# The query's decay term of three attention pairs: added by VectorE as a column, in place of a TensorE product

### What is the reference?

```python
log_f = jax.nn.log_sigmoid(f_g.astype(jnp.float32) + b_f.astype(jnp.float32))
decay = jnp.cumsum(log_f, axis=1).transpose(0, 2, 1)
...
        sc = jnp.einsum('bhqd,bhkd->bhqk', qc, k).astype(jnp.float32) * scale
        if decay is not None:
            dq = lax.dynamic_slice_in_dim(decay, q_start, Q_BLOCK, axis=2)
            sc = sc + dq[..., None] - decay[:, :, None, :]
        sc = jnp.where(k_pos[None, :] <= q_pos[:, None], sc, NEG_INF)
        p = jax.nn.softmax(sc, axis=-1).astype(v.dtype)
        return jnp.einsum('bhqk,bhkd->bhqd', p, v)
```

### What was edited?

The product that adds the query's running sum is left out for each head and query tile. In each of the two layers two small transposes on PE turn the six rows of running sums into columns in a free part of bank 7, and VectorE copies these 12 columns to SBUF. VectorE then adds the column of its head and the mask to the scores, in one instruction for each query tile, where one instruction for both tiles multiplied by the scale and added the mask. The scale, 1/8, of the forgetting pairs moves into the exponential on ACT and into the negation of the maxima.

```diff
@@ -240,7 +240,7 @@
         self.lat_pe = line("latent_pe", ("q_sum", "kv_sum", "rot", "va", "vf"))
         self.lat_act = line("latent_act", ("abs", "exp", "ln", "km", "vm", "qm"))
         self.lat_dve = line("latent_dve", ("fg", "f", "logf", "scan", "cum", "neg", "rq", "qcos", "ksin", "kcos",
-                                           "qrot", "krot", "va", "vf"))
+                                           "fcol", "qrot", "krot", "va", "vf"))
         self.att = [tuple(line(f"attend{side}_{e}", steps) for e, steps in (
             ("pe", ("scores", "turned", "out")), ("act", ("p0", "p1", "p2", "p3", "pt")),
             ("dve", ("s0", "s1", "m0", "m1", "neg", "recip", "probs", "out")))) for side in range(2)]
@@ -336,7 +336,7 @@
     k.va, k.vf, k.vm = m.put("v_moba", [P, 2, 3 * P]), m.put("v_fox", [P, 2, 3 * P]), m.put("v_mla", [P, 2, S])
     k.abuf = [[m.put(f"{n}{i}", shape) for n, shape in (("scores", [P, 2, S + P]), ("probs_t", [P, 2, S + P]),
                                                        ("softmax", [P, 3, 4]))] for i in range(2)]
-    k.dec = m.put("decay", [XH_, 4, S])
+    k.dec, k.fcol = m.put("decay", [XH_, 4, S]), m.put("decay_cols", [P, 2 * XH_])
     k.lat_h, k.lat_l = m.put("latent_hi", [P, 3, S], F32R), m.put("latent_lo", [P, 3, S], F32R)
     assert m.at <= late
     m.at = after
@@ -2275,6 +2275,8 @@
             nc.tensor.matmul(k.bank(4 + i)[0:QKD, :], con2(k, "rot", slice(0, QKD))[:, 0:QKD],
                              flat(k.qm[0:QKD, 2 * i:2 * i + 2, :]), start=True, stop=True)
         nc.tensor.wait_ge(k.lat_dve.sem, k.lat_dve.on(r, "neg"))
+        for t in range(2):
+            nc.tensor.transpose(k.bank(7)[:, S + t * XH_:S + t * XH_ + XH_], k.dec[:, 2, tile(t)], k.ident(XH_))
         nc.tensor.matmul(k.bank(7)[rr, 0:S], con2(k, "rot", rr)[:, rr], k.kr[rr, 0, :], start=True,
                          stop=True).then_inc(pe.sem, pe.one(r, "rot"))
         turned("va", k.pa, [key_bank(k, l), key_bank(k, l) + 1])
@@ -2384,6 +2386,7 @@
     nc.vector.tensor_tensor(k.kr[rr, 0, :], k.kr[rr, 0, :], con2(k, "cos", rr), ALU.mult).then_inc(
         d.sem, d.one(r, "kcos"))
     nc.vector.wait_ge(d.sem, d.on(r, "kcos"))
+    nc.vector.tensor_copy(k.fcol[:, :], k.bank(7)[:, S:S + 2 * XH_]).then_inc(d.sem, d.one(r, "fcol"))
     nc.vector.tensor_tensor(k.qm[0:QKD, :, :], k.qm[0:QKD, :, :], rq, ALU.add).then_inc(d.sem, d.one(r, "qrot"))
     for h in range(MH):
         ins = nc.vector.tensor_tensor(k.km[rr, h, :], k.kr[rr, 0, :], k.kr[rr, 1, :], ALU.add)
@@ -2439,8 +2442,6 @@
             out, more = bank(h)[:, o:o + keys], kind == "fox"
             if more:
                 pick = k.ident(XH_)[:, 2 * c + h:2 * c + h + 1]
-                nc.tensor.matmul(out, cum[:, tile(t)], pick.to_broadcast([XH_, keys]), start=False, stop=False,
-                                 skip_group_check=True)
                 ins = nc.tensor.matmul(out, pick.to_broadcast([XH_, P]), neg[:, 0:keys], start=False, stop=True,
                                        skip_group_check=True)
     ins.then_inc(pe.sem, pe.one(r, "scores"))
@@ -2468,11 +2469,12 @@
 def act_attend(k, r, n, side):
     nc, (pe, act, dve), (s, pt, red) = k.nc, k.att[side], k.abuf[side]
     bank = lambda i: k.bank(4 + 2 * side + i)
+    scale = float(HD) ** -0.5 if PAIRS[2 * n + side][0] == "fox" else 1.0
     yield
     yield
     nc.scalar.wait_ge(dve.sem, dve.on(r, "neg"))
     for a, h, o, keys in PARTS:
-        nc.scalar.activation(s[:, h, o:o + keys], s[:, h, o:o + keys], FN.Exp, bias=red[:, 0, a:a + 1],
+        nc.scalar.activation(s[:, h, o:o + keys], s[:, h, o:o + keys], FN.Exp, scale=scale, bias=red[:, 0, a:a + 1],
                              accum_out=red[:, 1, a:a + 1]).then_inc(act.sem, act.one(r, f"p{PARTS.index((a, h, o, keys))}"))
     yield
     yield
@@ -2492,14 +2494,20 @@
     yield
     nc.vector.wait_ge(pe.sem, pe.on(r, "scores"))
     for h in range(2):
-        bias = k.t5[:, 2 * c + h, :] if kind == "moba" else con2(k, "mask")
-        nc.vector.scalar_tensor_tensor(s[:, h, :], bank(h)[:, 0:S + P], scale, bias, ALU.mult, ALU.add).then_inc(
-            dve.sem, dve.one(r, f"s{h}"))
+        if kind == "fox":
+            for t, o, keys in ((1, 0, S), (0, S, P)):
+                ins = nc.vector.scalar_tensor_tensor(
+                    s[:, h, o:o + keys], bank(h)[:, o:o + keys], k.fcol[:, t * XH_ + 2 * c + h:t * XH_ + 2 * c + h + 1],
+                    con2(k, "mask")[:, o:o + keys], ALU.add, ALU.add)
+        else:
+            bias = k.t5[:, 2 * c + h, :] if kind == "moba" else con2(k, "mask")
+            ins = nc.vector.scalar_tensor_tensor(s[:, h, :], bank(h)[:, 0:S + P], scale, bias, ALU.mult, ALU.add)
+        ins.then_inc(dve.sem, dve.one(r, f"s{h}"))
     nc.vector.wait_ge(dve.sem, dve.on(r, "s1"))
     nc.vector.tensor_reduce(red[:, 0, 0:2], s[:, :, 0:S], AX_X, ALU.max).then_inc(dve.sem, dve.one(r, "m0"))
     nc.vector.tensor_reduce(red[:, 0, 2:4], s[:, :, S:S + P], AX_X, ALU.max).then_inc(dve.sem, dve.one(r, "m1"))
     nc.vector.wait_ge(dve.sem, dve.on(r, "m1"))
-    nc.vector.tensor_scalar(red[:, 0, :], red[:, 0, :], -1.0, None, ALU.mult).then_inc(dve.sem, dve.one(r, "neg"))
+    nc.vector.tensor_scalar(red[:, 0, :], red[:, 0, :], -scale if kind == "fox" else -1.0, None, ALU.mult).then_inc(dve.sem, dve.one(r, "neg"))
     yield
     yield
     nc.vector.wait_ge(act.sem, act.on(r, "p3"))
```

### What does the profiler show before the change?

The page is one execution under the profiler, slowest core; times in us unless marked ns, Lnnn a source line. Parts: engine busy times, 40 slices in busy tenths (PEclk is TensorE's granted clock), DMA queues, the critical chain, the costliest instruction groups (busy, mean ns, idle before and its releaser), DMA issues.

```text
span 2621.6 us, 50185 instructions
## 1 busy us (share of the span) xinstructions
PE 2405.8 (92%) x21244; PEld 2325.7 (89%) x21244; DVE 1642.1 (63%) x2542; ACT 1279.2 (49%) x1876; POOL 335.0 (13%) x182
## 2 busy tenths in 40 slices
PE   8998989977999999999799869999889899878998
PEld 8998878976999999989689769999877899867997
DVE  6655655676676566556556775766555775565774
ACT  5446533543554454465336435544434664435653
POOL 0003312410000000033114200000000340001420
PEclk9999989988999999999899979999997999978998
DMA  6655611641556565557116525666541566422663
GB/s 212 184 181 160 181 34 66 189 149 57 185 181 188 180 192 185 185 146 204 39 32 203 153 68 170 190 191 199 157 123 49 153 195 185 131 73 72 196 187 109
DMA packets 393884, 388.93 MB, mean 148 GB/s; under 512 B 25447, under 2 KB 390973, under 8 KB 392381
## 3 DMA queue, kind: packets, MB, share of 16 engines
q1 hardware_dynamic: 390128, 371.45, 46.7%
q10 hardware_dynamic: 3532, 14.28, 1.6%
HBM read 384.46 MB, written 1.17 MB: 147 GB/s over the span
## 4 chain that ended last, share of the span: by engine, by line
PE 74%; DVE 15%; ACT 7%; issue 3%; DMA 1%; POOL 0%; ACTq 0%; SPq 0%; DVEq 0%
PE psum L703 21%; PE psum L704 21%; PE psum L705 21%; DVE w_lo L544 3%; ACT w_hi L535 3%; PE psum L1305 3%; DVE psum L950 2%; DVE ssm_w L1719 1%; ACT psum L929 1%; PE psum L1640 1%; PE psum L2463 1%; PE psum L1817 1%; DVE pad L938 1%; PE psum L1370 1%; PE psum L1365 1%
## 5 line engine op out<-in xcount | busy, mean ns | idle before, releaser
L703 PE MATMUL psum<-x_hi,w_hi 128*128 128x256 f32 (+1 forms) x3936 | 1130.1, 287 | 50.7 <-DVE x_lo L779 27.3
L544 DVE TENSOR_TENSOR w_lo<-raw,w_hi 128x1024 fp32r<-128x1024 f32 (+2 forms) x610 | 729.4, 1204 | 633.6 <-ACT w_hi L535 631.6
L704 PE MATMUL psum<-x_lo,w_hi 128*128 128x256 f32 (+1 forms) x3936 | 1113.1, 283 | 0.0
L705 PE MATMUL psum<-x_hi,w_lo 128*128 128x256 f32 (+1 forms) x3936 | 1112.6, 283 | 0.0
L535 ACT CAST w_hi<-raw 128x1024 fp32r<-128x1024 f32 x720 | 722.5, 1024 | 328.6 <-PE psum L705 308.1
L703 PEld LDWEIGHTS psum<-x_hi,w_hi 128*128 128x128 f32 (+1 forms) x3936 | 757.9, 193 | 63.5 <-issue 37.9
L704 PEld LDWEIGHTS psum<-x_lo,w_hi 128*128 128x128 f32 (+1 forms) x3936 | 755.2, 192 | 2.8 <-issue 1.0
L705 PEld LDWEIGHTS psum<-x_hi,w_lo 128*128 128x128 f32 (+1 forms) x3936 | 755.7, 192 | 0.4
L544 POOL TENSOR_TENSOR w_lo<-raw,w_hi 128x1024 fp32r<-128x1024 f32 x110 | 272.2, 2475 | 1812.1 <-ACT w_hi L535 1812.1
L703 PE MATMUL psum<-hid_hi,w_hi 128*128 128x256 f32 x1056 | 295.8, 280 | 0.7 <-DVE hid_lo L2636 0.7
L704 PE MATMUL psum<-hid_lo,w_hi 128*128 128x256 f32 x1056 | 295.7, 280 | 0.0
(11 more groups left out here) (320 smaller groups left out, 2959.4 us busy)
## 6 DMA issues: line engine op xcount, KB each, us to landing
raw<-in_w_in SPq DMA_DIRECT2D x448, 256.0 KB, 3.1
raw<-in_ffn_w_in SPq DMA_DIRECT2D x352, 256.0 KB, 3.4
raw<-in_ffn_w_out SPq DMA_DIRECT2D x176, 256.0 KB, 3.2
raw<-in_w_up SPq DMA_DIRECT2D x176, 256.0 KB, 3.3
raw<-in_w_down SPq DMA_DIRECT2D x88, 256.0 KB, 3.1
raw<-in_ssm_w_branch SPq DMA_DIRECT2D x64, 256.0 KB, 3.2
ssm_spread<-row_scratch ACTq DMA_DIRECT2D x8, 1024.0 KB, 5.0
raw<-in_dn_w_branch SPq DMA_DIRECT2D x32, 256.0 KB, 3.1
```

The lines of the kernel that those rows point to most:

```text
L544: eng.tensor_tensor(k.lo[b % RING][:, 0:n], k.raw[b % RING][:, 0:n], k.hi[b % RING][:, 0:n].bitcast(F32), ALU.subtract).then_inc(k.lo_made ...
L703: nc.tensor.matmul(out, wh, xh, start=start, stop=False, skip_group_check=True)
L704: nc.tensor.matmul(out, wh, xl, start=False, stop=False, skip_group_check=True)
L705: return nc.tensor.matmul(out, wl, xh, start=False, stop=stop, skip_group_check=True)
```

### How fast was the old version?

| | |
|---|---|
| time, median of 3 runs | 2620.87 us (2616.07 to 2622.11) |
| profiled execution: time, span | 2623.18 us, 2621.6 us |
| PE busy | 2405.8 us (92%) |
| DVE busy | 1642.1 us (63%) |
| ACT busy | 1279.2 us (49%) |
| chain that ended last | PE 74%, DVE 15%, ACT 7%, issue 3% |
| granted TensorE clock, 1995 to 2010 us and 2010 to 2025 us (first layer's fourth round) | 0.84 and 0.77 |
| granted TensorE clock, 2370 to 2385 us (second layer's last two rounds) | 0.68 |
| PE busy in these three stretches of 15 us | 15.00, 15.00 and 15.00 us |

### What was predicted before the run?

The prediction took PE to set the time where the forgetting pairs run: 10.9 us of products removed, less 0.9 for transposes and 1.2 for VectorE's split scores, is 8.8 us less, giving 2612 us, range 2604 to 2619.

### What happened to the run time?

The edit saved 0.52% of the run time.

| | before | after |
|---|---|---|
| time, median (before: the three runs above and seven more, beside the change) | 2615.54 us (2611.50 to 2622.11, 10 runs) | 2602.24 us (2596.56 to 2608.36, 10 runs) |
| ratio to before, 95% interval | | 0.9948 (0.9933 to 0.9962) |
| profiled execution, span | 2621.6 us | 2605.0 us |
| PE busy | 2405.8 us | 2384.3 us |
| stretch A, first layer | 35.43 us | 28.98 us |

The account below looks back on a forecast made before the run.

Parts of the forecast that it names:

- PE as the limit: In both stretches with forgetting pairs PE sets the time, so the 24 removed products, 10.9 us, are all on path.
- The price of a product: Removed query products: 0.43 and 0.22 us at full clock, 0.85 and 0.43 at half; 5.2 us first layer, 5.7 second.
- The step that failed: Scores of forgetting pairs: removed products priced at the clock they had, 1.30 us a pair at full, 2.56 at half.
- The costs: Four small transposes 0.9 us; VectorE's split scores 0.3 us a pair, 1.2 us in all; copy and exponential's scale nothing.
- The opposite case: PE waits longer for softmax, gets half clock in the weight stream, loses its gain: about 2623 us; slower, chance 0.06.

### Why the prediction had the direction right and the size too small

**The main cause.** The kernel became faster because 24 products of six rows left PE's path: stretch A, the third and fourth rounds of attention, went from 35.43 to 28.98 us in the first layer and from 35.43 to 28.99 in the second, together 12.9 us of the 13.3 us measured. With only these products put back on PE (and the column that VectorE adds made zero), and all else as changed, the kernel took 1.0002 (0.9989 to 1.0015) of the time before and the stretch 35.9 us. The transposes, the copy and VectorE's extra instructions are no part of the gain.

**PE as the limit: right before the change, and only in part after it.** The prediction said that PE sets the time in both rounds, so that each product taken away is gained in full. In the kernel before, PE indeed never waits for the softmax in these rounds; its only wait there is 1.1 us for the copy of the values. In the kernel after it does. PE's wait for the division of the scores in the first layer (in total, times, longest, us), and VectorE's instructions in the third round (start us, us, instruction, idle before and its releaser):

```profile
PE psum L2455 <- DVE scores L2517: 1.6, 3, 1.2
...
1986.86 1.02 DVE L2367 COPY v_fox<-psum 128x384 f32<-128x384 f32 x2 [1.02 <-PE psum L2268]
...
1989.00 1.22 DVE L544 TENSOR_TENSOR w_lo<-raw,w_hi 128x1024 fp32r<-128x1024 f32 x1
1990.13 1.02 DVE L2504 SCALAR_TENSOR_TENSOR scores<-psum,con 128x384 f32<-128x384 f32 x2
...
1992.31 1.39 DVE L2499 SCALAR_TENSOR_TENSOR scores<-psum,decay_cols,con 128x256 f32<-128x256 f32 x4
```

VectorE has no gap from the copy to the negation of the second side's maxima (1994.96 us); ACT's exponentials and VectorE's division follow, and PE's transposes start at 1998.15 us. The third round went from 15.43 to 14.34 us: 1.1 us gained of the 1.3 us taken off PE. That is about what was forecast (1.30 less 0.3 for VectorE), though the path had changed. In the fourth round the scores on PE went from 10.72 to 5.50 us, and from their end to the second side's transposes VectorE and ACT set the time, 6.11 us.

**The price of a product: right, with one misread window.** It was read from the chain at each clock, 0.43 and 0.22 us at full and 0.85 and 0.43 at half. In the first layer's fourth round the removed products were worth 1.30 + 2.56 = 3.86 us by that. For the second layer the prediction divided the price of all three pairs by 0.68, the mean clock from 2370 to 2385 us. That window holds the fourth round's scores and the stream behind them, and not the third round's scores, which ran at 1.00. By its rows the second layer is like the first: 5.2 us in place of 5.7.

**The step that failed: the clock was held fixed for the work that stays.** The sum doubled the removed products' prices where they had run at half clock, and left every product that stays as it was. But in the fourth round the scores shrank by 5.2 us in the first layer and 5.3 in the second, not 3.9. The other 1.4 us in each came from products that stay: side 1's products of queries and keys and of the key's sum now end before the clock falls (2006.70 us against 2007.15), where before they ran at 0.50 to 0.53 of full clock. A second, smaller term was put at nothing: PE now transposes the first side's probabilities while VectorE still divides the second's, so that six transposes in place of twelve stand at the end of the fourth round, which is 0.44 us shorter there (3.03 us in place of 3.47, at the full clock in both). The fourth round's gain in the first layer is then 3.86 + 1.36 + 0.44 us, less the 0.30 us by which the softmax path (6.11 us) is longer than the stream on PE was (5.81 us), 5.36 us in all. The stretch was forecast 4.6 us shorter in the first layer and 5.1 in the second (the products less VectorE's cost), and was 6.4 in both: 3.2 us of the 4.5 us between the forecast gain of 8.8 us and the measured 13.3 (3.8 us, had the second layer been priced by its rows). The remaining 1.3 us lies within the interval of the measurement (10 to 18 us).

**The costs: right in sum.** The prediction took 0.9 us for the four transposes, which cost 0.4 us on the chain, and nothing for the copies, which cost 0.3 us; together 0.8 us for 0.9, two errors that cancel. It took 0.3 us for VectorE's split of a pair's scores, and it was 0.3 to 0.4 us on the chain.

**The opposite case: its mechanism exists, and not here.** The prediction's strongest way to slower was that PE waits longer for the softmax, is granted the half clock, and loses what it gained. The kernel without the key's product as well did just this in its third round: PE was busy for 1.24 of 3.60 us, was granted 0.50 of the clock in the 3.40 us behind, and the round took 16.7 us in place of 14.3, the stretch 30.9 us in place of 29.0. After the change as made, the weight stream fills most of the wait: PE's longest is 1.2 us, and the clock stays at 1.00 through the third round.

**What moves the clock.** With six-row products PE was busy without a gap and the clock still fell to half, twice in the stretch. With 128-row products put back in the same places the windows over the 10.4 us of the fourth round's scores show 1.00 and 0.99, and the fall came at their end. The Trainium skill, "TensorE: Matmul & The Clock Gate", section "What's actually happening", says that the gate follows how busy PE has been recently. The traces agree for idle time (the 0.50 above came behind a wait) and not for busy time as the profile counts it: in the kernel before, 2.40 of 2.40 us busy came right before a stretch at 0.53. The difference between the kernels is not one of a single execution: the mean clock of a whole execution had a median of 0.950 in 19 runs of the kernel before (0.947 to 0.953), 0.955 in the ten after the change (0.952 to 0.957), 0.9475 in ten with the six-row products back (0.945 to 0.953) and 0.953 in ten with the 128-row products (0.951 to 0.956). That the number of rows in use is the cause is not shown. The kernel with 128 rows also has longer intervals between its six-row products and other values in the put-back ones, and neither was tried by itself; and in its second layer the clock fell within the third round's scores all the same.

**The absolute time.** The forecast of 2612 us started from 2620.87 us, the median of three runs. With seven more the median was 2615.54, which put the result another 5 us below the forecast. From 2615.54 us the same sum would have led to 2606.7, so more than half of the miss in the absolute time, 5.3 of 9.8 us, is the starting point and not the sum.

### What carries over to other kernels?

Price work that leaves an engine by the stretch it leaves, and ask of TensorE's clock what the rest will run at when it is gone: in these scores six-row products came with a fall of the clock that lengthened what stood beside and behind them. Look on each waiting chain for the engine that comes next: here PE never waited for the softmax before the change, and did so in both rounds after it. Past the point where VectorE and ACT set the pace, shorter scores left PE idle, a half clock followed, and the stretch grew longer, so leaving out more of such products is no gain by itself. And start a forecast from enough runs: three of them put the start 5 us off, as much as the sum itself missed.

### What did the runs show of the hardware that I had not expected?

- TensorE with no idle time fell to half clock under runs of float32 products of which many have six rows (0.53 and 0.50 of full clock with 3.00 of 3.00 and 2.80 of 2.80 us busy), and in the same round later under products of 128 rows in turn with six-row ones (1.00 and 0.99 over the 10.4 us of scores, 0.73 behind them). Rows, pace and values differ together between the two, so which of them counts is open.
- Products of 128 and of six rows in turn cost 0.63 us each for 256 columns and 0.42 for 128, at full clock; six-row products in a row cost 0.43 and 0.22. That is 0.2 us for each change between the kinds; in the kernel before, too, the first six-row product behind one of 64 rows took 0.63 us and the next 0.43. The Trainium skill, "TensorE: Matmul & The Clock Gate", section "Why this matters for your kernels", has a single product of 32 rows take as long as one of 128. In turn the two kinds do take the same here (0.63 and 0.62 us); no run had 128-row products in a row to compare. What these runs show is that the order of the two kinds has a price.
- Less work on PE can make the same stretch longer: 30.9 us without any six-row product in the scores, 29.0 us with one for each head and query tile, because PE waited for the softmax and then computed at 0.50 of the clock.
